# Depthwise convolution of a decoder step: the samples' part to GpSimd, first taps to ScalarE, two more paired taps to VectorE

### What is the reference?

```
a, g  = split(x @ w_glu + b_glu)          # 1024 -> 2 x 1024
u     = a * sigmoid(g)
u_ext = concat([state(30 rows), u])       # zeros for the prompt, a state per sampled sequence
c     = depthwise_causal_conv(u_ext, w_dw) + b_dw     # width 31, each feature by itself
c     = silu(layer_norm(c)) ;  out = c @ w_out + b_out
```

### Which lines change?

In words: `PE_TAPS` is 8 instead of 10 for blocks 0 to 6, so VectorE does 8 paired taps in each and meets the first in step 7. The samples' convolution leaves VectorE: GpSimd does it in a buffer of its own, `prods` (128 x 992), as a product, five halving sums in place and a bias, each waiting for the one before. ScalarE writes the first `even` and `odd` tap (`first_taps`), right behind the tails. In the last block VectorE's weight split moves behind the centring of the layer norm's first half. Users of the samples' columns wait for `g_sd`: `states_in`, u of block m+2, the mean products of chunks 2 and 3. The room for `prods` is made by halving the scratch for the descriptors of GpSimd's DMAs to 8192 bytes. A few semaphores in the attention are merged.

```diff
-PE_TAPS = (10, 10, 10, 10, 10, 10, 10, 16)
+PE_TAPS = (8, 8, 8, 8, 8, 8, 8, 16)
+    prods = tiny("prods", [P, NS * CW])
 def states_in(m):                       # in glu_act
     if m >= 2:
         act.wait_ge(g_cv, m - 1)
+        act.wait_ge(g_sd, m - 1)
+def first_taps(m):                      # in glu_act, called right behind tails(m)
+    us = u[m % 2]
+    act.wait_ge(g_u, m + 1)
+    if m >= 1:
+        act.wait_ge(g_cv, m)
+    if m == KB - 1:
+        act.wait_ge(g_tap, m)
+    nc.scalar.activation(second(m, 0, 513), us[:, 0:1025:2], ACT.Copy, scale=vec[:, m, V_DW:V_DW + 1]).then_inc(g_fa, 1)
+    nc.scalar.activation(mT[:, m, 0:NP:2], us[:, 1:1024:2], ACT.Copy, scale=vec[:, m, V_DW + 1:V_DW + 2]).then_inc(g_fa, 1)
 def glu_pool(pool):
+    def samples(m):
+        win = bass.AP(u[m % 2], WIN, [(UP, P), (ST + DQ, DB), (1, DQ), (1, CW)])
+        wv = bass.AP(vec, m * NV + V_DW, [(KB * NV, P), (0, DB), (0, DQ), (1, CW)])
+        smp = mT[:, m, NP:T]
+        pool.wait_ge(g_win, m + 1)
+        pool.wait_ge(g_u, m + 1)
+        nc.gpsimd.tensor_tensor(prods[:].rearrange("p (b q w) -> p b q w", b=DB, q=DQ), win, wv, ALU.mult).then_inc(g_sp, 1)
+        rows, n = prods[:].rearrange("p (s w) -> p s w", w=CW), 7 * m + 1
+        for w, keep in ((15, 16), (8, 8), (4, 4), (2, 2), (1, 1)):
+            pool.wait_ge(g_sp, n)
+            out = smp.rearrange("p (s w) -> p s w", w=1) if w == 1 else rows[:, :, 0:w]
+            nc.gpsimd.tensor_tensor(out, rows[:, :, 0:w], rows[:, :, keep:keep + w], ALU.add).then_inc(g_sp, 1)
+            n += 1
+        pool.wait_ge(g_sp, n)
+        nc.gpsimd.tensor_scalar(smp, smp, vec[:, m, V_BDW:V_BDW + 1], None, ALU.add).then_inc(g_sp, 1)
+        pool.wait_ge(g_sp, n + 1)
+        pool.sem_inc(g_sd, 1)
     for m in range(KB):
+        samples(m)
         pool.wait_ge(g_tre, m + 1)
 def glu_dve(dve):                       # per block
     if m >= 2:
         dve.wait_ge(g_tap, m - 1)
         dve.wait_ge(g_ut, m - 1)
+        dve.wait_ge(g_sd, m - 1)
...
-    split_lo(dve, 2 * m + 3, 1)
+    if m < KB - 1:
+        split_lo(dve, 2 * m + 3, 1)
+    dve.wait_ge(g_u, m + 1)
...
-    then(nc.vector.tensor_tensor(prods.rearrange("p (b q w) -> p b q w", b=DB, q=DQ), win, wv, ALU.mult))
-    own()
-    smp = mT[:, m, NP:T]
-    then(nc.vector.tensor_reduce(smp, prods.rearrange("p (s w) -> p s w", w=CW), mybir.AxisListType.X, ALU.add))
-    own()
-    then(nc.vector.tensor_scalar(smp, smp, vec[:, m, V_BDW:V_BDW + 1], None, ALU.add))
     for a in range(EV):
+        if a == 1:
+            dve.wait_ge(g_fa, 2 * m + 1)
+        if a >= 2:
+            own(1)
         if a >= 1:
+            tap_into(even, us[:, 2 * a:2 * a + 1025:2], weight(2 * a))
+        if a == 1:
+            dve.wait_ge(g_fa, 2 * m + 2)
...
 def ln_pe_mean(pe, k0, k1, halves=(0, 1)):
     for c in range(4):
+        if c == 2:
+            pe.wait_ge(g_sd, k + 1)
 def ln_dve_centre(dve, half, s0):
     squares_paired(KB - 2)
+    if half == 0:
+        split_lo(dve, 2 * KB + 1, 1)
...
-    nc = bacc.Bacc("TRN2", target_bir_lowering=False, num_devices=1)
+    nc = bacc.Bacc("TRN2", target_bir_lowering=False, num_devices=1, dynamic_dma_scratch_size=8192)
```

### What did one profiled run look like?

One profiled execution on the slowest core, in us unless ns is written; L12 is line 12 of the kernel. 1 busy time (PEld: TensorE's weight loads), 2 busy tenths in 40 slices (PEclk: granted clock), 3 DMA queues, 4 the chain that ended last, 5 costly groups with the idle time before them and its releaser, 6 DMA issues. The chain is left out here.

```text
span 3192.4 us, 67415 instructions
## 1 busy us (share of the span) xinstructions
PE 3129.2 (98%) x27420; PEld 2834.5 (89%) x27420; DVE 2034.3 (64%) x3085; ACT 1368.0 (43%) x2275; POOL 193.7 (6%) x351
## 2 busy tenths in 40 slices
PE   7999899999999999999999999999999999999998
PEld 6887799999999999999766666666799999999998
DVE  6999577763565535644587778777657764465533
ACT  4222553223333333333577777677643223333332
POOL 0000000000000001231110001101000000000000
PEclk8999799999999999999999999999999999999999
DMA  3111122333333334565899999999632333333332
GB/s 112 37 39 30 35 87 86 88 92 105 109 110 90 91 104 143 158 199 165 303 373 385 386 390 389 391 383 373 251 107 86 93 93 97 112 109 97 90 105 89
DMA packets 476759, 525.23 MB, mean 165 GB/s; under 512 B 20339, under 2 KB 397804, under 8 KB 476250
## 3 DMA queue, kind: packets, MB, share of 16 engines
q1 hardware_dynamic: 463286, 477.91, 44.6%
q0 software_dynamic: 13104, 42.83, 4.0%
q10 hardware_dynamic: 62, 0.19, 0.0%
HBM read 486.90 MB, written 33.95 MB: 163 GB/s over the span
## 5 line engine op out<-in xcount | busy, mean ns | idle before, releaser
L335 DVE TENSOR_TENSOR wlo<-raw,whi 128x1024 fp32r<-128x1024 f32 x368 | 450.5, 1224 | 585.5 <-ACT whi L331 572.6
L331 ACT CAST whi<-raw 128x1024 fp32r<-128x1024 f32 x368 | 386.1, 1050 | 965.8 <-PE PS L871 936.2
L871 PE MATMUL PS<-xfh,whi 128*128 128x264 f32 (+1 forms) x3072 | 631.1, 287 | 0.9 <-DVE wlo L335 0.9
L871 PE MATMUL PS<-xfl,whi 128*128 128x264 f32 (+1 forms) x3072 | 625.3, 285 | 0.0
L871 PE MATMUL PS<-xfh,wlo 128*128 128x264 f32 (+1 forms) x3072 | 624.1, 284 | 0.0
L871 PEld LDWEIGHTS PS<-xfh,whi 128*128 128x128 f32 x3072 | 479.3, 188 | 4.6 <-issue 1.4
L871 PEld LDWEIGHTS PS<-xfl,whi 128*128 128x128 f32 x3072 | 478.9, 188 | 0.0
L871 PEld LDWEIGHTS PS<-xfh,wlo 128*128 128x128 f32 x3072 | 478.3, 188 | 0.0
L871 PE MATMUL PS<-pA,whi 128*128 128x264 f32 x2048 | 332.9, 284 | 0.0
L871 PEld LDWEIGHTS PS<-pA,whi 128*128 128x128 f32 x2048 | 282.4, 188 | 0.4
L1898 PE MATMUL PS<-ident,kr 128*128 128x128 f32 x2048 | 276.6, 276 | 0.3 <-ACT kt L2029 0.3
(11 more groups left out here) (317 smaller groups left out, 5123.8 us busy)
## 6 DMA issues: line engine op xcount, KB each, us to landing
kr<-in_cache_k SPq DMA_DIRECT2D x256, 512.0 KB, 6.5
vr<-in_cache_v SPq DMA_DIRECT2D x256, 512.0 KB, 6.3
raw<-in_ffn_w_gate SPq DMA_DIRECT2D x88, 512.0 KB, 3.8
raw<-in_ffn_w_up SPq DMA_DIRECT2D x88, 512.0 KB, 3.8
raw<-in_ffn_w_down SPq DMA_DIRECT2D x64, 512.0 KB, 4.0
raw<-in_ffn_w_down SPq DMA_DIRECT2D x32, 384.0 KB, 3.4
raw<-in_conv_w_glu SPq DMA_DIRECT2D x16, 512.0 KB, 3.9
raw<-in_conv_w_out SPq DMA_DIRECT2D x16, 512.0 KB, 3.9
```

Of the source, the lines that this page charges most:

```text
L331: nc.scalar.copy(whi[b][:], raw[b][:]).then_inc(w_hi, 1)
L335: nc.vector.tensor_tensor(wlo[b][:], raw[b][:], whi[b][:].bitcast(F32), ALU.subtract).then_inc(w_lo, 1)
L871: mm = nc.tensor.matmul(PS[:, s + c, 0:c1 - c0], wt[t % RING][:, kw + k, :], x(k0 + k)[:, c0:c1], start=start and k == 0 and wt is whi and ...
```

### How fast was the old version?

| | us |
|---|---|
| median of 3 runs | 3193.28 (3191.72 to 3196.57) |
| the profiled execution, its own time | 3194.07 |
| its span, first to last instruction | 3192.4 |
| TensorE matmul busy | 3129.2 (98%) |
| VectorE busy | 2034.3 (64%) |
| ScalarE busy | 1368.0 (43%) |
| GpSimd busy | 193.7 (6%) |
| granted TensorE clock, mean | 0.990 |

### What happened to the run time?

The kernel needs nearly the same time, 0.35% more.

The changed kernel takes 3205.55 us (median of 7 runs, 3203.23 to 3207.21) against 3193.28: ratio 1.0035, 95% interval 1.0025 to 1.0044. That is 12.3 us slower. The profiled execution took 3203.23 us, the fastest of the seven, with a span of 3201.5.

What follows compares the result with a forecast made beforehand. VectorE was taken to set the pace, TensorE just ahead. The terms: -14.1 us without GpSimd's cost plus 25.2 for GpSimd gave +11 on the profiled 3194.07 or median 3193.28, forecast 3204.5 us, range 3178 to 3214.

Steps and rivals of the forecast that it cites:

- block 0, first paired tap: VectorE in block 0: TensorE's sums, with four records fewer, would be ready at 86.42 us instead of 88.14.
- u(1): Start of block 1's first VectorE work: six tap instructions more after the wait, so 103.79 us, 2.26 later than before.
- block without GpSimd: Middle block on VectorE, GpSimd left aside: 32.84 - 2.59 (samples) - 0.79 (first taps) + 1.33 (two paired taps) = 30.79 us.
- end without GpSimd: Start of the last mean product on VectorE, GpSimd left aside: 312.3 us against 326.4, a gain of 14.1.
- C, cost of GpSimd a block: VectorE time lost to GpSimd's 1952 two-input elements: 3.6 us a block (3.0 to 4.3), paid in seven blocks, 25.2 us.
- last block, wait for ScalarE's first tap: Last block: VectorE, without the weight split, wants ScalarE's first tap at 2.0 us and gets it at 2.5: +0.5 us.
- end of the convolution: Last mean product on VectorE near 337 us against 326.43; a microsecond there was taken as one at the kernel's end.
- The mechanism: In SBUF, GpSimd's reading passes and VectorE's two-operand instructions exclude one another, so each GpSimd pass pushes VectorE's chain; chance 0.50.
- Rival 1: VectorE keeps its pace beside GpSimd, which waits for gaps or holds the port only for moments: -14 us, 3179; chance 0.25.
- rival 3: Lock plus clock drop: TensorE waits some 3.9 us a block, then runs partly at half speed: +25 to +40 us; chance 0.08.
- A clock under 1.00 between 100 and 300 us: Listed sign that the forecast is wrong: TensorE's granted clock below 1.00 during the convolution's blocks.
- Put at nothing: Priced at 0: split behind the centring, merged semaphores, layer norm's wait, queued state stores; smaller scratch 0, at most a microsecond.

Runs made afterwards that it cites:

- no_samples: Changed kernel with GpSimd's product, sums and bias of the samples left out, outputs set to zero by one write: 3180.70 us, ratio 0.9962 to the kernel before.

### Why was the prediction right, step by step?

The range, 3178 to 3214 us, reached from clearly faster to clearly slower, so a time inside it proves little. What tests the prediction are the terms:

| step | predicted | measured |
|---|---|---|
| block 0, first paired tap | 86.42 | 86.22 |
| u(1) | 103.79 | 103.59 |
| block without GpSimd | 30.79 | 30.78 (no_samples) |
| end without GpSimd | 312.3 | 312.36 |
| C, cost of GpSimd a block | 3.6 (3.0 to 4.3) | 3.76 |
| block with GpSimd | 34.4 | 34.54 |
| last block, wait for ScalarE's first tap | 0.5 | 0.51 |
| end of the convolution | 337 | 337.99 |
| median | 3204.5 | 3205.55 |

**The mechanism** was the forecast one, and the experiments show it from four sides: without the arithmetic it is gone, with writes it is gone, with one read it halves, and beside VectorE instructions with one operand it is gone. The rule of the Trainium skill (SBUF — State Buffer, "Who interferes with whom"), that only GpSimd instructions which read SBUF contend with VectorE's two-input ones, holds in all four. In the prediction I gave the section a wider sense than it has: the words that who comes first holds the pair for the whole instruction stand there for VectorE's two-port modes; of two-input reads it says that they contend, and calls the pair an exclusive lock. With VectorE as holder the whole instruction is what the earlier trace rows shows, but not with the one-input GpSimd pass of 4.16 us, beside which VectorE lost 0.77.

**The size.** The bounds from the earlier trace rows (1.67 to 2.3 ns an element) held the measured 1.93 to 2 ns. Some of that is luck: the lower bound took the price of a write (0.83 ns) for that of a read, which no row backed, and writes turned out to cost VectorE nothing; it happens that one read costs it 0.80 ns. The loss also isn't 3.76 us in every block: in the last one the wait for ScalarE's first tap hides part of the product, and the loss is 3.07 us (27.14 from u to the last mean product against 24.07 in no_samples). Rival 1 fell because the scan's 0.1 us in the earlier trace rows was small only for being 128 one-input elements: 128 x 0.80 ns is just 0.10 us. All eight scans of 512 that began some 10 ns behind a select took 1.36 us; the eight that began 0.15 us behind one took 1.25 to 1.26, no loss at all, so when the two meet counts too.

**The clock (rival 3)** came true in part and cost nothing that can be seen. TensorE waited 5.70 us before the taps at 177.72 and the granted clock was 0.50 in that stretch, the 1.2 GHz level. The second stretch at 0.50 followed a wait of 3.79 us, the very size for which I had no row; behind the waits of 1.78, 1.64 and 2.11 us in the other blocks the clock stayed at 1.00. But the pace did not change: 34.52 us in block 3 and 34.51 in block 5, where the clock fell, 34.50 to 34.58 in the others. TensorE has some 4 us a block to spare (34.5 - 30.5, an estimate). "A clock under 1.00 between 100 and 300 us", which I had listed as a sign against me, was a bad sign to choose. The waits were also not the even 3.9 us that I named but 1.6 to 5.7: after a long one TensorE is behind, and the next is short.

**From the end of the convolution to the end.** I carried the 11 us over one to one. The medians differ by 12.3, the profiled spans by 9.1 only (3201.5 - 3192.4), with 11.6 at the convolution's end. Most of the gap between 12.3 and 9.1 is the choice of execution: the profiled one lies 0.8 us above its median before and 2.3 below it after. Of the 2.5 us that came back behind the convolution, the same stretch of products with TensorE busy throughout shows 1.7. First before, then after:

```profile
358.40:384.00 25.60, 25.60 (x189) 25.40 (x188) 13.50 (x21) 14.84 (x22) 0.00 (x0) 0.87 0.22 62
```

```profile
369.80:393.70 23.90, 23.90 (x188) 23.72 (x187) 13.49 (x21) 14.68 (x22) 0.00 (x0) 0.93 0.23 67
```

The granted clock was at 0.50 for 6.8 us of it before and for 3.4 after. So how long the clock is low behind the convolution differs by microseconds between executions, and the carry of one to one is good to that only: by no_samples 14.1 us won at the convolution's end were 12.7 in the medians. The 12.3 has an interval of 8 to 14 us, which holds 9.1 and 11.6 too.

**Put at nothing.** The smaller scratch, the merged semaphores and the split behind the centring were still in no_samples, which ended 0.1 us from the computed 312.3; they cost nothing there. What they do later in the run was not separated.

### What carries over to other kernels?

Before work goes from a full VectorE to an idle GpSimd, ask whether GpSimd reads SBUF while VectorE works on two SBUF operands. Here each element that GpSimd read that way was taken from VectorE, and GpSimd, at 2 ns for a two-input element, was here dearer (3.76 us) than the work it took over (2.59 us). ScalarE's idle time was free to use, but only in a place of its order where nothing stands behind it. And a balance between two full engines (10 or 8 taps) has to be set after the other moves are priced, not with them.

### What did the hardware show that I had not expected?

- A GpSimd pass with one input (992 elements, 4.16 us) lasts longer than one with two (2.97) beside the same VectorE work, while costing VectorE far less (0.77 against 1.93 us). Why it lasts so long is open.
- GpSimd and VectorE hand over instruction by instruction: in block 3 five GpSimd passes each got in behind exactly one VectorE instruction, with no idle time recorded on VectorE. In block 2 the product stood through two. Neither starved.
- A ScalarE pass over 32 elements costs 0.22 us in a row of 30 (6.62 us), so 31 of them are as long as nine of its 0.74 us passes over 512.
